# Rotary scores of an attention loop as pairs of 64-row tiles, two steps at a time, on eight Trainium2 cores

## The chip, the cores and the metric

One Trainium2 chip, all 8 cores, one launch. Every core runs the same program on its own 1,024 tokens and works out the keys and values of all 8,192 tokens for itself; the cores exchange nothing. The metric is device time in microseconds of the slowest core. In the profile PE is TensorE (PEld its weight loads), DVE VectorE, ACT ScalarE, POOL GpSimd, SP SyncE.

## What is computed

A decoder layer with three branches. The change concerns branch B, latent attention with 16 heads, whose score is a 128-deep product (nope) and a 64-deep product of rotated vectors (rotary). Cut to what matters:

```python
def apply_rope(t, cos, sin):
    t1, t2 = jnp.split(t, 2, axis=-1)
    return jnp.concatenate([t1 * cos - t2 * sin, t2 * cos + t1 * sin], axis=-1)

def latent_attention(c_q, c_kv, k_rope, cos, sin, q_norm_g, w_uq, kv_norm_g, w_ukv):
    q = (rmsnorm(c_q, q_norm_g) @ w_uq).reshape(B, S, 16, 192)
    q_nope, q_pe = jnp.split(q, [128], axis=-1)
    q_pe = apply_rope(q_pe, cos, sin)
    kv = (rmsnorm(c_kv, kv_norm_g) @ w_ukv).reshape(B, S, 16, 256)
    k_nope, v = jnp.split(kv, [128], axis=-1)
    k_pe = apply_rope(k_rope, cos, sin)            # 64 wide, shared by the heads
    s = (q_nope . k_nope + q_pe . k_pe) * 192 ** -0.5, causal mask
    return softmax(s) @ v
```

Before it the layer projects the tokens to c_q, c_kv and k_rope; after it come the gates of branch B, the memory branch, the spatial gating branch, the merge and the output projection.

## The kernel before

**Stages.** From 0 to about 415 us the latents of all tokens are computed; from 415 to 1696 us the attention loop runs; from 1696 us to the end come dense projections of 128x512 matmuls (line 312 and others). Each engine has one queue in program order, written out by hand through `sc.add(engine, ...)`; a wait is made wherever a tile or an SBUF page is read or written by another engine.

**Steps.** `steps_of` (line 675) cuts a head into 41 steps in three passes over the core's 8 query blocks (blocks 0 to 2, 3 to 5, 6 and 7), 26 steps in the first two passes (`n_ab`) and 15 in the third (`n_c`). Over 16 heads that makes 656 steps. A step has `n` query columns (384, 256 or 128) and 2, 4 or 8 key blocks of 128. `emit_qk` (line 774) issues for each key block one nope matmul (line 786: weights kT, moving qn) and then one rotary matmul (line 792: weights kpe2, moving qr), both on the full 128x128 array, and both into the two PSUM banks of the step, `sb` and `sb + 1`. Four banks (0 to 3) hold the scores of two steps. `emit_exp` (line 799) is one exponential on ACT over both banks into one of four `pT` buffers; `emit_min` (line 806) masks on DVE; `emit_pv` (line 817) multiplies with the values (line 828, matmuls of 129 columns).

**Why the rotary product is 128 deep.** kpe2 holds the 64 rotated key rows twice, at partitions 0 to 63 and 64 to 127. The head's weights give the 64 rotary query rows and, below them, the same rows with their halves swapped. `emit_qr` (line 727) multiplies all 128 rows by a table Tq (cosines above, signed sines below) in one DVE instruction straight from PSUM. The sum over 128 rows then does the addition of the rotation.

**Fill.** Between scores and values PE works on the next head's projections in units of half a bank: `q_units` (line 700; line 713), `k_units` (line 731; line 742) and `v_units` (line 749; line 762). Each pair of units uses one of two banks, 4 and 5, in turn, which DVE empties (lines 719, 728, 746, 767). In the third pass `mixed` deals out 32 units over 15 steps in the order Q, K, V of tile 0, then the rotary Q of the first half, K and V of tile 1, and so on, so that rotary Q falls on units 6, 7 and 18, 19; in the first two passes 40 units of K and V go over 25 steps.

**Order per step.** Scores of step g+1 and its exponential; mask of step g; fill; values of step g-1. `emit_final` (line 833) closes a pass: DVE normalises, PE transposes (line 850), DVE copies (line 853).

**Last head.** Without a fill in its third pass. From its 27th step SP loads 8 pieces of 512 KB (`load_stg`, line 911) and DVE scales each into hT (`scale_stg`, line 915), one per step; eight other pieces were loaded and scaled one per head in heads 1 to 8. The weight ring of the next stage has its sixth buffer at 28 KB.

Of the kernel before, what the change touches and what calls it, by code (L numbers as in the profile page):

```python
# [257 lines left out]
def build():  # L258
# [5 lines left out]
    memT = dt("memT", [P, 4096], F32, kind="ExternalInput").ap()  # L264
# [15 lines left out]
    sb = lambda name, shape, dtype: es.enter_context(nc.sbuf_tensor(name, shape, dtype))  # L280
# [73 lines left out]
    def rot(name, n):  # L354
        v = cnt_[name] % n
        cnt_[name] += 1
        return v
# [299 lines left out]
        place(("pT", i), 153 + 2 * i, 2)  # L657
    rt1 = v2(143, 512, F32)
    place("rt1", 143, 2)
    maskb = v3(161, 8, 128)  # L660
    place("maskb", 161, 2)
    on = [v3(163 + i, 3, 128) for i in range(2)]
# [8 lines left out]
    def head_weights():  # L671
        w, wr = wsh.next()
        return w.rearrange("p (k c) -> p k c", k=4), wr
# [51 lines left out]
        return units  # L725

    def emit_qr(hd, hs, b):
        sc.add("dve", lambda h: h.scalar_tensor_tensor(out=qr[hd % 2][:, hs], in0=ps[:, b, :], scalar=QSC, in1=Tq[:, hs], op0=ALU.mult, op1=ALU.mult),  # L728
               reads=pregs(b, 1) + ("Tq0", "Tq1"), writes=(("qr", hd % 2, hs.start),))

    def k_units(t, wh, wr):
        st = {}
# [38 lines left out]
    def tile_units(t, wh, wr):  # L771
        return k_units(t, wh, wr) + v_units(t, wh, wr)

    def emit_qk(s):
        sb = 2 * rot("sb", 2)
        s["sb"] = sb
        hd, n, G = s["hd"], s["n"], s["G"]
        c0, c1 = s["jl"] * 128, (s["jb"] + 1) * 128
        masked = G >= s["ja"]
        q_, r_ = qn[hd % 2], qr[hd % 2]  # L780

        def fn(h):
# [12 lines left out]
        sc.add("pe", fn, reads=tuple(sorted({("kT", ke // 4) for ke in s["kes"]})) + tuple(sorted({("kpe2", ke // 4) for ke in s["kes"]}))  # L795
               + tuple(("qn", hd % 2, o) for o in (0, 512)) + tuple(("qr", hd % 2, o) for o in (0, 512)),
               writes=pregs(sb))

    def emit_exp(s):
        w = s["n"] * len(s["kes"])  # L800
        pt = rot("pt", 4)
        s["pt"] = pt
        sb = s["sb"]
        sc.add("act", lambda h: h.activation(out=pT[pt][:, :, 0:w], in_=ps[:, sb:sb + 2, 0:w], func=AF.Exp), reads=pregs(sb), writes=(("pT", pt),))  # L804

    def emit_min(s):
        if s["G"] < s["ja"]:
            return
        k0, m, n, pt = s["kes"][0] % 8, len(s["kes"]), s["n"], s["pt"]
        for r in range(2):  # L810
            ev = pT[pt][:, r, 0:m * n].rearrange("p (i c) -> p i c", c=n)[:, :, 0:128]
            mv = maskb.rearrange("p (i r) c -> p r i c", r=2)[:, r, k0 // 2:k0 // 2 + m, :]
            sc.add("dve", lambda h, ev=ev, mv=mv: h.tensor_tensor(out=ev, in0=ev, in1=mv, op=ALU.min), reads=(("pT", pt), "maskb"), writes=(("pT", pt),))
# [87 lines left out]
    for k in range(16):  # L901
        place(("hT", k), HT_KB[k], 2)
    HT = tuple(("hT", k) for k in range(16))
    STG_KB = [32 + 4 * i for i in range(8)] + [137, 141]
    stg = [v2(kb, 1024, F32) for kb in STG_KB]
    for i in range(10):
        place(("stg", i), STG_KB[i], 4)

    def load_stg(k):
        i = 8 + k % 2 if k < 8 else k - 8  # L910
        sc.dma("sp", lambda h, sem: h.dma_start(out=stg[i], in_=xoT_d[:, k * 1024:(k + 1) * 1024]).then_inc(sem, 16), "stg%d" % i, 1, writes=(("stg", i),))

    def scale_stg(k):
        i = 8 + k % 2 if k < 8 else k - 8
        sc.add("dve", lambda h: h.scalar_tensor_tensor(out=hT(k), in0=stg[i], scalar=small[:, SM_GPRE + k:SM_GPRE + k + 1],
                                                     in1=rstd_o, op0=ALU.mult, op1=ALU.mult), reads=(("stg", i), "rstd_o", "small"), writes=(("hT", k),))

    MSC = float(512.0 ** -0.5)
    pl_z = []
    for c in range(16):  # L920
# [31 lines left out]
    for k in range(16):  # L952
        place(("ym", k), 32 + 2 * k, 2)

    def mixed(hd, wh, wr):
        a = q_units(hd, wh, wr)
        out = []
        for t in range(6):
            out += a[2 * t:2 * t + 2] + tile_units(t, wh, wr)
        return out  # L960

    pend = {}

    emit_qk(all_steps[0])
    emit_exp(all_steps[0])
    for g, s in enumerate(all_steps):
        i, hd = s["i"], s["hd"]
        if i == n_ab and hd + 1 < NHEAD:
            whn, wrn = head_weights()
            fill = mixed(hd + 1, whn, wrn)  # L970
            done, span_, base = 0, n_c, n_ab
        elif i == 0:
            if hd > 0:
                fill = []
                for t in range(6, 16):
                    fill += tile_units(t, whn, wrn)
            done, span_, base = 0, n_ab - 1, 0
        if hd == NHEAD - 1:
            if i == 0:
                wsz.prefetch(2)  # L980
            if i == n_ab:
                for k in range(8, 16):
                    load_stg(k)
                wsz.prefetch(6)
                sc.dma("pool", lambda h, sem: h.dma_start(out=v2(189, 4096), in_=memT[:, :]).then_inc(sem, 16), "memn", 1, writes=("memn",))
            if i >= n_ab + 5 and i - n_ab - 5 < 8:
                scale_stg(8 + i - n_ab - 5)
        if hd == 0 and i >= 4 and i < 12:
            sl = slice((i - 4) * 128, (i - 3) * 128)
            sc.add("dve", lambda h, sl=sl: h.reciprocal(out=rstd_o[:, sl], in_=rstd_o[:, sl]), reads=("rstd_o",), writes=("rstd_o",))  # L990
        if 1 <= hd < 9:
            if i == 0:
                load_stg(hd - 1)
            if i == n_ab:
                scale_stg(hd - 1)
        if g + 1 < len(all_steps):
            emit_qk(all_steps[g + 1])
            emit_exp(all_steps[g + 1])
        emit_min(s)
        goal = min(len(fill), -(-len(fill) * (i - base + 1) // span_))  # L1000
        while done < goal:
            fill[done]()
            done += 1
        if i == per_head - 1:
            fill, done = [], 0
        if g in pend:
            pend.pop(g)()
        for s in ([all_steps[g - 1]] if g else []) + ([s] if g + 1 == len(all_steps) else []):
            ob = emit_pv(s)
            if s["last"]:  # L1010
                pend[g + 2] = emit_final(s, ob)
    for g in sorted(pend):
        pend[g]()


    def next_pair():
        return 2 * rot("pp", 3)

    def single():
        return 6 + rot("sg", 2)  # L1020

    def proj(ws, act3, act_regs, parts=(range(16),)):
        w, wr = ws.next()
        w3 = w.rearrange("p (k c) -> p k c", k=16)
        b = next_pair()
        for ks in parts:
            sc.add("pe", lambda h, ks=ks: mm32(b, w3, act3, h, ks), reads=(wr,) + tuple(act_regs[ks.start:ks.stop]), writes=pregs(b))
        return b

    def mem_k(c):  # L1030
        w, wr = wsz.next()
# [439 lines left out]
```

## Time and profile before

| what | us |
|---|---|
| median of 3 runs | 3503.81 |
| the three runs | 3503.81, 3646.15, 3240.55 |
| profiled execution, its own time | 3240.4 |
| its span on the slowest core | 3238.5 |
| shortest span of a core in it | 3231.2 |
| outside the span | 1.9 |

The durations in this document are those of the profiled execution. Its mean granted TensorE clock is 0.988 to 0.992 of full speed on the eight cores.

### The profile page before, as it was taken

Reading aid. Unit: us, or ns where it says so; the run is one execution under the profiler, and the core shown is the slowest. Engines: PE = TensorE matmul, PEld = TensorE weight load, DVE = VectorE, ACT = ScalarE, POOL = GpSimd, SP = SyncE. Lnnn points to the kernel's source line nnn. Section 1 sums busy time; section 2 is a strip of 40 time slices with the busy share of each in tenths; the row PEclk is TensorE's granted clock in tenths of the full one; section 3 lists DMA queues with packets and bytes.
Section 4 is the critical chain, followed back from the end, with each engine's and each line's share of the span. In section 5 each row is a group of like instructions: output and inputs, shape, how many; then the busy total and the mean of one; then the engine's idle time right before and its main releaser. Section 6 shows DMA issues by size and latency. Waiting matters only on the chain.

```text
span 3238.5 us, 61861 instructions; the slowest of 8 cores (3231.2 to 3238.5 us)
## 1 busy us (share of the span) xinstructions
PE 3136.9 (97%) x25408; PEld 1926.5 (59%) x25408; DVE 1181.8 (36%) x2246; ACT 1020.9 (32%) x1211; POOL 154.0 (5%) x292
## 2 busy tenths in 40 slices
PE   5999999999999999999999998999999999999998
PEld 3555577777777777777775444444444444444443
DVE  5444454444444444444451004326143111111115
ACT  3565444444444444444442111111110000000012
POOL 1000000000000000000001110000000000000010
PEclk8999999999999999999999999999999999999999
DMA  9555300000000000000047785245443444444485
GB/s 164 97 99 89 66 8 15 15 15 15 15 15 8 8 8 8 8 8 8 16 102 119 130 135 87 46 85 98 74 81 67 76 75 78 78 75 76 78 169 156
DMA packets 49811, 208.08 MB, mean 64 GB/s; under 512 B 5888, under 2 KB 6016, under 8 KB 46336
## 3 DMA queue, kind: packets, MB, share of 16 engines
q0 software_dynamic: 41472, 174.15, 32.0%
q1 hardware_dynamic: 8064, 29.99, 3.3%
q8 instruction: 207, 3.39, 0.4%
q14 instruction: 68, 0.56, 0.1%
HBM read 369.85 MB, written 8.39 MB: 117 GB/s over the span
## 4 chain that ended last, share of the span: by engine, by line
PE 91%; DVE 3%; DMA 3%; issue 1%; ACT 1%; POOL 0%; DVEq 0%; SPq 0%; ACTq 0%; POOLq 0%
PE ps L312 24%; PE ps L1355 10%; PE ps L828 8%; PE ps L786 8%; PE ps L792 8%; PE ps L762 7%; PE ps L742 7%; PE ps L517 4%; PE ps L1407 3%; PE ps L1232 3%; DMA AR<-xaT 2%; PE ps L1141 2%; PE ps L713 1%; PE ps L1087 1%; PE ps L1038 1%
## 5 line engine op out<-in xcount | busy, mean ns | idle before, releaser
L804 ACT ACTIVATE AR<-ps 128x768 bf16<-128x768 f32 (+1 forms) x656 | 603.6, 920 | 668.7 <-PE ps L792 595.8
L312 PE MATMUL ps<-AR 128*128 128x512 bf16 x3584 | 788.3, 380 | 1.8 <-DVE AR L1179 1.8
L312 PEld LDWEIGHTS ps<-AR 128*128 128x128 bf16 x3584 | 350.2, 98 | 421.7 <-issue 5.0
L828 PE MATMUL ps<-AR 128*128 128x129 bf16 x4608 | 373.2, 221 | 8.2 <-DVE AR L767 5.2
L786 PE MATMUL ps<-AR 128*128 128x256 bf16 (+2 forms) x2176 | 358.6, 279 | 1.8 <-DVE AR L728 0.9
L792 PE MATMUL ps<-AR 128*128 128x256 bf16 (+2 forms) x2176 | 358.4, 279 | 0.0
L828 PEld LDWEIGHTS ps<-AR 128*128 128x128 bf16 x4608 | 303.5, 98 | 73.7 <-issue 10.5
L1355 PE MATMUL ps<-AR 128*128 128x512 bf16 x1536 | 340.9, 380 | 0.0
L517 PE MATMUL ps<-AR 128*128 128x512 bf16 x1024 | 268.1, 391 | 35.1 <-DMA AR<-xaT 35.1
L762 PE MATMUL ps<-AR 128*128 128x128 bf16 x4096 | 289.8, 220 | 4.6 <-DVE AR L585 3.7
L762 PEld LDWEIGHTS ps<-AR 128*128 128x128 bf16 x4096 | 259.9, 98 | 56.9 <-issue 6.9
L742 PE MATMUL ps<-AR 128*128 128x512 bf16 x1024 | 284.0, 380 | 1.9 <-DVE AR L746 1.9
L746 DVE CAST AR<-ps 128x512 bf16<-128x512 f32 x256 | 176.7, 690 | 254.0 <-PE ps L742 254.0
L1355 PEld LDWEIGHTS ps<-AR 128*128 128x128 bf16 x1536 | 150.8, 98 | 181.8 <-issue 2.1
L323 POOL DMA_DIRECT2D AR<-wts x256 | 135.7, 532 | 2567.9 <-PE ps L828 1266.9
L767 DVE CAST AR<-ps 128x512 bf16<-128x512 f32 x256 | 177.5, 693 | 219.2 <-PE ps L762 213.2
L1336 ACT ACTIVATE AR<-ps,smallc 128x1024 f32<-128x1024 f32 x48 | 53.5, 1114 | 604.4 <-PE ps L312 604.4
L792 PEld LDWEIGHTS ps<-AR 128*128 128x128 bf16 x2176 | 198.8, 98 | 54.6
L518 PE MATMUL ps<-AR 128*128 128x64 bf16 x1024 | 200.6, 196 | 0.0
L517 PEld LDWEIGHTS ps<-AR 128*128 128x128 bf16 x1024 | 102.7, 100 | 161.3 <-issue 49.9
L786 PEld LDWEIGHTS ps<-AR 128*128 128x128 bf16 x2176 | 173.5, 98 | 9.4 <-issue 2.7
L1361 DVE TENSOR_TENSOR AR<-ps,AR 128x1024 f32<-128x1024 f32 x32 | 39.2, 1225 | 375.3 <-PE ps L1355 375.3
(158 smaller groups left out, 2317.6 us busy)
## 6 DMA issues: line engine op xcount, KB each, us to landing
AR<-wts POOLq DMA_DIRECT2D x256, 512.0 KB, 5.1
AR<-xaT POOLq DMA_DIRECT2D x14, 2048.0 KB, 15.5
AR<-xoT SPq DMA_DIRECT2D x16, 512.0 KB, 4.8
AR<-xo SPq DMA_DIRECT2D x8, 1024.0 KB, 10.7
y<-AR SPq DMA_DIRECT2D x16, 512.0 KB, 6.7
AR<-xaT POOLq DMA_DIRECT2D x8, 512.0 KB, 29.8
AR<-rows SPq DMA_DIRECT2D x12, 256.0 KB, 5.7
AR<-wcA POOLq DMA_DIRECT2D x4, 576.0 KB, 16.9
```

What stands on the lines that cost most here:

```text
L312: ins = h.matmul(ps[:, out_pair_b + half, :], w3[:, k, :], act3(k)[:, half * 512:(half + 1) * 512], start=(k == 0), stop=(k == 15))
L517: h.matmul(ps[:, bank, :], xs, wca[:, k, 0:512], start=(k == 0), stop=(k == 15))
L518: ins = h.matmul(ps[:, kr, b * 64:(b + 1) * 64], xs, wca[:, k, 512:576], start=(k == 0 and (u >= NQ or b == 0)), stop=(k == 15), skip_grou ...
L742: ins = h.matmul(ps[:, b, :], wh[:, k, 256:384], ckvn[:, k, t * 512:(t + 1) * 512], start=(k == 0), stop=(k == 3))
L746: sc.add("dve", lambda h: h.tensor_copy(out=kT[:, t * 512:(t + 1) * 512], in_=ps[:, b, :]), reads=pregs(b, 1), writes=(("kT", t),))
L762: ins = h.matmul(ps[:, b, bi * 128:(bi + 1) * 128], ckvn[:, k, blk * 128:(blk + 1) * 128], wh[:, k, 384:512], start=(k == 0), stop=(k == 3))
L767: sc.add("dve", lambda h: h.tensor_copy(out=vaug[:, t * 4:(t + 1) * 4, 0:128], in_=ps[:, b, :].rearrange("p (a b) -> p a b", a=4)), reads= ...
L786: h.matmul(ps[:, sb + r, i * n:(i + 1) * n], kT[:, kb * 128:(kb + 1) * 128], q_[:, c0:c1], start=(i == 0), stop=False, skip_group_check=True)
L792: ins = h.matmul(ps[:, sb + r, i * n:(i + 1) * n], kpe2[:, kb * 128:(kb + 1) * 128], r_[:, c0:c1], start=False, stop=True, skip_group_chec ...
L804: sc.add("act", lambda h: h.activation(out=pT[pt][:, :, 0:w], in_=ps[:, sb:sb + 2, 0:w], func=AF.Exp), reads=pregs(sb), writes=(("pT", pt),))
L828: ins = h.matmul(ps[:, ob, o:o + 129], pT[pt][:, r, i * n + (j - s["jl"]) * 128:i * n + (j - s["jl"] + 1) * 128], vaug[:, kb, :], start=(k ...
L1355: ins = h.matmul(ps[:, b2 + half, :], w3[:, k, :], yfn(k)[:, half * 512:(half + 1) * 512], start=(k == 0), stop=(k == 15))
```

## The change

Five edits, all around the attention loop.

1. Rotary queries. `emit_qr` copies the PSUM bank on ACT into an SBUF tile rt0 (f32, scaled), and DVE then does four instructions of 64 partitions x 512: the lower half times sines into rt1, the upper half times cosines into rt0, and their sum written twice, to partitions 0 to 63 and 64 to 127 of qr. So qr holds the finished rotated query twice.
2. Scores. `emit_qk2` takes two steps. One PE piece issues the rotary matmuls of both steps, each 64 deep, alternately from partitions 0 to 63 (key block ke, bank sb) and 64 to 127 (key block ke+1, bank sb+1), and then the nope matmuls of the first step; a second piece issues the nope matmuls of the second step. The rotary product now opens the accumulation. Each exponential waits for its own step's piece.
3. Order. For each pair of steps: scores and exponentials of the next pair, masks of this pair, then for each of its two steps fill and values. The values of a step come after the scores of the next pair.
4. rt0 takes the place (179 KB) where hT(7) was built early, so 7 pieces are scaled in heads 1 to 7 and 9 in the last head; the late staging buffer of piece 7 lies at 28 KB, and 5 weight pieces are prefetched there in place of 6.
5. `next_pair`, `single` and `proj` move up in the file; `proj` gains two arguments that nothing here uses.

```diff
+    rt0 = v2(179, 512, F32)
+    place("rt0", 179, 2)
...
     def emit_qr(hd, hs, b):
-        sc.add("dve", lambda h: h.scalar_tensor_tensor(out=qr[hd % 2][:, hs], in0=ps[:, b, :], scalar=QSC, in1=Tq[:, hs], op0=ALU.mult, op1=ALU.mult),
-               reads=pregs(b, 1) + ("Tq0", "Tq1"), writes=(("qr", hd % 2, hs.start),))
+        o = qr[hd % 2]
+        n = hs.start
+        sc.add("act", lambda h: h.activation(out=rt0, in_=ps[:, b, :], func=AF.Copy, scale=QSC), reads=pregs(b, 1), writes=("rt0",))
+        sc.add("dve", lambda h: h.tensor_tensor(out=rt1[0:64, :], in0=rt0[64:128, :], in1=Tq[64:128, hs], op=ALU.mult), reads=("rt0", "Tq1"), writes=("rt1",))
+        sc.add("dve", lambda h: h.tensor_tensor(out=rt0[0:64, :], in0=rt0[0:64, :], in1=Tq[0:64, hs], op=ALU.mult), reads=("rt0", "Tq0"), writes=("rt0",))
+        for p0 in (0, 64):
+            sc.add("dve", lambda h, p0=p0: h.tensor_tensor(out=o[p0:p0 + 64, hs], in0=rt0[0:64, :], in1=rt1[0:64, :], op=ALU.add),
+                   reads=("rt0", "rt1"), writes=(("qr", hd % 2, n),))
...
+    def emit_qk2(pair_):
+        for s in pair_:
+            s["sb"] = 2 * rot("sb", 2)
+
+        def fn(h):
+            for s in pair_:
+                sb, n, c0, c1 = s["sb"], s["n"], s["jl"] * 128, (s["jb"] + 1) * 128
+                r_ = qr[s["hd"] % 2]
+                for i, ke in enumerate(s["kes"]):
+                    for r in range(2):
+                        kb = ke + r
+                        h.matmul(ps[:, sb + r, i * n:(i + 1) * n], kpe2[r * 64:r * 64 + 64, kb * 128:(kb + 1) * 128],
+                                 r_[r * 64:r * 64 + 64, c0:c1], start=(i == 0), stop=False, skip_group_check=True)
+            return nope(h, pair_[0])
+
+        def nope(h, s):
...
+                for i, ke in enumerate(s["kes"]):
+                    for r in range(2):
+                        kb = ke + r
+                        ins = h.matmul(ps[:, sb + r, i * n:(i + 1) * n], kT[:, kb * 128:(kb + 1) * 128], q_[:, c0:c1],
+                                       start=False, stop=True, skip_group_check=True)
+            return ins
...
+        sc.add("pe", fn, reads=tuple(rd), writes=tuple(q for s in pair_ for q in pregs(s["sb"])))
+        emit_exp(pair_[0])
+        sc.add("pe", lambda h: nope(h, pair_[1]), reads=tuple(rd), writes=pregs(pair_[1]["sb"]))
+        emit_exp(pair_[1])
...
-    STG_KB = [32 + 4 * i for i in range(8)] + [137, 141]
+    STG_KB = [32 + 4 * i for i in range(8)] + [137, 28]
...
+    NEARLY = 7
...
+    pairs = [(all_steps[q], all_steps[q + 1]) for q in range(0, len(all_steps), 2)]
+    emit_qk2(pairs[0])
+    for pi_, pr in enumerate(pairs):
+        if pi_ + 1 < len(pairs):
+            emit_qk2(pairs[pi_ + 1])
+        for s in pr:
+            emit_min(s)
+        for s in pr:
...
+            goal = min(len(fill), -(-len(fill) * (i - base + 1) // span_))
+            while done < goal:
+                fill[done]()
+                done += 1
...
             ob = emit_pv(s)
             if s["last"]:
-                pend[g + 2] = emit_final(s, ob)
+                pend.setdefault(pi_ + 1, []).append(emit_final(s, ob))
```

## Rows read from the trace of the kernel before

**Rows 1.** The page: its head, and busy time by engine.

```profile
span 3238.5 us, 61861 instructions; the slowest of 8 cores (3231.2 to 3238.5 us)
...
PE 3136.9 (97%) x25408; PEld 1926.5 (59%) x25408; DVE 1181.8 (36%) x2246; ACT 1020.9 (32%) x1211; POOL 154.0 (5%) x292
```

**Rows 2.** The page: the chain that ended last, by engine.

```profile
PE 91%; DVE 3%; DMA 3%; issue 1%; ACT 1%; POOL 0%; DVEq 0%; SPq 0%; ACTq 0%; POOLq 0%
```

**Rows 3.** Windows, the attention loop: length, PE, PEld, DVE, ACT, POOL busy, clock, DMA.

```profile
415.50:1696.10 1280.60, 1270.14 (x14329) 1011.61 (x14330) 611.85 (x1351) 604.84 (x657) 12.19 (x23) 1.00 0.08 17
```

**Rows 4.** Groups by shape: count, busy us, mean ns, idle before and its releaser.

```profile
L792 PE MATMUL ps<-AR 128*128 128x256 bf16 x1152 | 172.8, 273 | 0.0
...
L792 PE MATMUL ps<-AR 128*128 128x384 bf16 x640 | 156.3, 326 | 0.0
...
L792 PE MATMUL ps<-AR 128*128 128x128 bf16 x384 | 29.3, 219 | 0.0
...
L804 ACT ACTIVATE AR<-ps 128x1024 bf16<-128x1024 f32 x336 | 344.1, 1024 | 367.0 <-PE ps L792 338.2 <-DVE AR L813 24.0 <-PE ps L742 3.3
...
L804 ACT ACTIVATE AR<-ps 128x768 bf16<-128x768 f32 x320 | 259.4, 811 | 301.7 <-PE ps L792 257.6 <-DVE AR L813 32.1 <-DVE AR L840 11.9
```

**Rows 5.** Timeline, one step of 384 columns: start, length, engine, line, count.

```profile
1002.40 0.49 PE L786 MATMUL ps<-AR 128*128 128x384 bf16 x2
...
1003.05 0.59 PE L742 MATMUL ps<-AR 128*128 128x512 bf16 x2
...
1003.49 0.51 PE L828 MATMUL ps<-AR 128*128 128x129 bf16 x6
...
1003.77 0.15 PEld L786 LDWEIGHTS ps<-AR 128*128 128x128 bf16 x2
1003.83 0.49 PE L786 MATMUL ps<-AR 128*128 128x384 bf16 x2
```

**Rows 6.** Timeline, one step of 256 columns in the last head.

```profile
1677.17 0.60 PE L786 MATMUL ps<-AR 128*128 128x256 bf16 x4
...
1677.60 0.60 PE L792 MATMUL ps<-AR 128*128 128x256 bf16 x4
...
1678.04 0.63 PE L828 MATMUL ps<-AR 128*128 128x129 bf16 x8
...
1678.35 1.02 ACT L804 ACTIVATE AR<-ps 128x1024 bf16<-128x1024 f32 x1 [0.31 <-PE ps L792]
...
1678.50 0.60 PE L786 MATMUL ps<-AR 128*128 128x256 bf16 x4
```

**Rows 7.** Timeline, one step of 128 columns, and the fill behind it.

```profile
1667.18 0.61 PE L786 MATMUL ps<-AR 128*128 128x128 bf16 x8
...
1668.07 0.61 PE L762 MATMUL ps<-AR 128*128 128x128 bf16 x8
```

**Rows 8.** Groups by shape: a weight load, and the nearest DVE rows for `emit_qr`.

```profile
L742 PEld LDWEIGHTS ps<-AR 128*128 128x128 bf16 x1024 | 98.6, 98 | 69.9 <-issue 3.0
...
L728 DVE SCALAR_TENSOR_TENSOR AR<-ps,AR 128x512 bf16<-128x512 f32 x32 | 22.1, 692 | 51.1 <-PE ps L713 51.1
...
L1443 DVE TENSOR_TENSOR AR<-AR 128x1024 f32<-128x1024 f32 x16 | 19.6, 1226 | 2.2 <-DVE AR L1440 1.4
```

**Rows 9.** Groups on ACT from 1930 to 2060 us, where copies and exponentials alternate.

```profile
L1120 ACT ACTIVATE AR<-ps 128x512 bf16<-128x512 f32 x16 | 9.6, 597 | 38.0 <-PE ps L1114 38.0
...
L1145 ACT ACT_TABLE_LOAD x2 | 2.6, 1283 | 13.2 <-PE ps L1141 13.2
```

**Rows 10.** Timeline, the first scores of the loop.

```profile
415.64 0.48 PE L786 MATMUL ps<-AR 128*128 128x384 bf16 x2 [0.95 <-DVE AR L728]
```

**Rows 11.** Timeline, the end of the loop.

```profile
1688.62 2.48 DVE L915 SCALAR_TENSOR_TENSOR AR<-AR,smallc 128x1024 bf16<-128x1024 f32 x2 [6.26 <-DMA AR<-xoT]
...
1691.85 2.49 PE L828 MATMUL ps<-AR 128*128 128x129 bf16 x24 [2.95 <-DVE AR L813]
```

**Rows 12.** The chain in order of time, the same place: start, us, what.

```profile
1670.08 18.45 DMA AR<-xoT
```

More of the change, by code:

```diff
@@ L797, in emit_qk @@
                writes=pregs(sb))
+    def emit_qk2(pair_):
[12 more added lines that the diff above has]
+        def nope(h, s):
+            ins = None
+            if True:
+                sb, n, c0, c1 = s["sb"], s["n"], s["jl"] * 128, (s["jb"] + 1) * 128
+                q_ = qn[s["hd"] % 2]
+                for i, ke in enumerate(s["kes"]):
[4 more added lines that the diff above has]
+            return ins
+        rd = {}
+        for s in pair_:
+            for ke in s["kes"]:
+                rd[("kT", ke // 4)] = rd[("kpe2", ke // 4)] = None
+            for o in (0, 512):
+                rd[("qn", s["hd"] % 2, o)] = rd[("qr", s["hd"] % 2, o)] = None
+        sc.add("pe", fn, reads=tuple(rd), writes=tuple(q for s in pair_ for q in pregs(s["sb"])))
+        emit_exp(pair_[0])
+        sc.add("pe", lambda h: nope(h, pair_[1]), reads=tuple(rd), writes=pregs(pair_[1]["sb"]))
+        emit_exp(pair_[1])
     def emit_exp(s):
@@ L909, in load_stg @@
     def load_stg(k):
-        i = 8 + k % 2 if k < 8 else k - 8
+        i = (8 if k < 7 else 9) if k < 8 else k - 8
         sc.dma("sp", lambda h, sem: h.dma_start(out=stg[i], in_=xoT_d[:, k * 1024:(k + 1) * 1024]).then_inc(sem, 16), "stg%d" % i, 1, writes=(("stg", i),))
     def scale_stg(k):
-        i = 8 + k % 2 if k < 8 else k - 8
+        i = (8 if k < 7 else 9) if k < 8 else k - 8
         sc.add("dve", lambda h: h.scalar_tensor_tensor(out=hT(k), in0=stg[i], scalar=small[:, SM_GPRE + k:SM_GPRE + k + 1],
                                                      in1=rstd_o, op0=ALU.mult, op1=ALU.mult), reads=(("stg", i), "rstd_o", "small"), writes=(("hT", k),))
+    NEARLY = 7
     MSC = float(512.0 ** -0.5)
@@ L953, in build, with next_pair, single, proj @@
         place(("ym", k), 32 + 2 * k, 2)
+    def next_pair():
+        return 2 * rot("pp", 3)
+    def single():
+        return 6 + rot("sg", 2)
+    def proj(ws, act3, act_regs, parts=(range(16),), b=None, later=None):
+        w, wr = ws.next()
+        w3 = w.rearrange("p (k c) -> p k c", k=16)
+        b = next_pair() if b is None else b
+        for ks in parts:
+            if later is not None and ks.start > 0:
+                later.append(lambda ks=ks: sc.add("pe", lambda h: mm32(b, w3, act3, h, ks), reads=(wr,) + tuple(act_regs[ks.start:ks.stop]), writes=pregs(b)))
+                continue
+            sc.add("pe", lambda h, ks=ks: mm32(b, w3, act3, h, ks), reads=(wr,) + tuple(act_regs[ks.start:ks.stop]), writes=pregs(b))
+        return b
     def mixed(hd, wh, wr):
@@ L962, in build @@
     pend = {}
[L964 to L1008, printed above, removed]
@@ new lines, in build @@
+    pairs = [(all_steps[q], all_steps[q + 1]) for q in range(0, len(all_steps), 2)]
[6 more added lines that the diff above has]
+        for s in pr:
+            i, hd = s["i"], s["hd"]
+            if i == n_ab and hd + 1 < NHEAD:
+                whn, wrn = head_weights()
+                fill = mixed(hd + 1, whn, wrn)
+                done, span_, base = 0, n_c, n_ab
+            elif i == 0:
+                if hd > 0:
+                    fill = []
+                    for t in range(6, 16):
+                        fill += tile_units(t, whn, wrn)
+                done, span_, base = 0, n_ab - 1, 0
+            if hd == NHEAD - 1:
+                if i == 0:
+                    wsz.prefetch(2)
+                if i == n_ab:
+                    for k in range(NEARLY, 16):
+                        load_stg(k)
+                    wsz.prefetch(NEARLY - 2)
+                    sc.dma("pool", lambda h, sem: h.dma_start(out=v2(189, 4096), in_=memT[:, :]).then_inc(sem, 16), "memn", 1, writes=("memn",))
+                if i >= n_ab + 5 and i - n_ab - 5 < 16 - NEARLY:
+                    scale_stg(NEARLY + i - n_ab - 5)
+            if hd == 0 and i >= 4 and i < 12:
+                sl = slice((i - 4) * 128, (i - 3) * 128)
+                sc.add("dve", lambda h, sl=sl: h.reciprocal(out=rstd_o[:, sl], in_=rstd_o[:, sl]), reads=("rstd_o",), writes=("rstd_o",))
+            if 1 <= hd < 1 + NEARLY:
+                if i == 0:
+                    load_stg(hd - 1)
+                if i == n_ab:
+                    scale_stg(hd - 1)
+            goal = min(len(fill), -(-len(fill) * (i - base + 1) // span_))
+            while done < goal:
+                fill[done]()
+                done += 1
+            if i == per_head - 1:
+                fill, done = [], 0
+            if s is pr[0] and pi_ in pend:
+                for un in pend.pop(pi_):
+                    un()
@@ L1009, in build @@
             ob = emit_pv(s)
             if s["last"]:
-                pend[g + 2] = emit_final(s, ob)
+                pend.setdefault(pi_ + 1, []).append(emit_final(s, ob))
     for g in sorted(pend):
[L1013 to L1028, printed above, removed]
+        for un in pend[g]:
+            un()
```

## The prediction

> **What bounds the kernel now.** I read the page first: PE is busy for 97% of the span, and the chain that ended last is PE for 91% [rows 1, 2]. The windows view of the attention loop says the same of the stretch that the change touches: in 1280.6 us PE is busy 1270.1, DVE 611.9, ACT 604.8, at full granted clock [rows 3]. So time is won here only by shortening PE's queue, and lost by any wait of PE. The groups by shape give the rotary matmuls and the exponentials [rows 4]. Their means overlap (matmuls are pipelined), so the price of a matmul is read from starts in the timeline: a step of 384 columns takes from 1002.40 to 1003.05 for four, 0.1625 each; one of 256 columns from 1677.17 to 1678.04 for eight, 0.109 each; one of 128 from 1667.18 to 1668.07 for sixteen, 0.0556 each [rows 5 to 7]. All are proportional to columns: weight loads are hidden, and nothing in the steady loop is left idle.
>
> **What the rotary products cost, and as pairs.** 640 x 0.1625 + 1152 x 0.109 + 384 x 0.0556 = 104.0 + 125.6 + 21.4 = 251.0 us [rows 4 to 7]. The change leaves their number and columns as they are, but two neighbours use different halves of the array's rows and different banks. If the halves work at the same time, a pair takes the time of one, or of its two weight loads where those are longer. The closest weight loads that I find are two within 0.15, where one takes 0.098, thus 0.052 apart [rows 5, 8]. Two loads take 0.104. Then 320 x 0.1625 + 576 x 0.109 + 192 x 0.104 = 52.0 + 62.8 + 20.0 = 134.8, a gain of **116.2**. Upper end 125.5 (all halved), lower end 0 (no overlap). I take 116.2.
>
> The Trainium skill, "TensorE: Matmul & The Clock Gate", Part 3 (packing small matmuls), says that matmuls in different row groups start about 4 ns apart and run together, and gives 3.07 times for four tiles. Every matmul of this trace uses the full array, so no row here can confirm it; by 3.07 of 4 a pair would give at most 1.54 instead of 1.86, and the gain would be an estimated 88.
>
> **Changing the array's shape.** Each pair of steps goes from full-array matmuls to 64-row ones and back: 328 x 2 = 656 changes. None stands in the trace. From below: 0. From above: what PE's pipeline holds. A matmul of 256 columns is shown as 0.273 and follows its neighbour after 0.109, so 0.164 is latency that back-to-back work hides [rows 4, 6]; if the next weight load may not go ahead either, 0.098 more, 0.262 [rows 8]. Between 0 and the latency I take the middle, 0.082, because part of that latency is the way to PSUM, which a change need not wait for: 656 x 0.082 = **+53.8**. Ends: 0 and +171.9.
>
> **Rotating the queries.** One DVE instruction of 0.692 becomes an ACT copy (nearest: 0.597) and four DVE instructions of 512 elements in f32. Two rows bound one: half of 1.226 is 0.61, and 0.692 for 512 elements from PSUM; I take 0.69 [rows 8, 9]. A handoff between engines costs 0.15 (the second 256-column group ends at 1678.20, its exponential starts at 1678.35) [rows 6], and I use it between dependent DVE instructions too. A burst is 0.60 + 0.15 + 4 x 0.69 + 3 x 0.15 = 3.96 from the start of the copy, 32 times. Busy time, +19 us on ACT and +66 on DVE, is covered by their idle halves [rows 3]. Copies among exponentials need no table loads: 16 copies and 2 loads where both alternate [rows 9].
>
> But DVE's queue is in order, and behind the burst stands the cast of K that frees the bank which the next-but-one bank user (units 12, 13 after rotary units 6, 7) needs. With unit = 0.43, values = 0.46, next pair's scores = 0.44 + 0.87 + 2 changes = 1.47 [rows 5, 6]: where the rotary unit is in the pair's first step, ACT still has both exponentials (free 1.75 after the last score), and the bank is free at 1.75 + 3.96 + 0.15 + 0.69 = 6.55. PE is there after 0.43 + 0.43 + 0.46 + 0.86 + 0.46 + 1.47 + 0.43 = 4.54: a wait of 2.0. The other three positions (either half, either step of the pair) give by the same count about 0.8, 0 and 0.9. Mean 0.9, 30 bursts: **+27**; ends 0 and +60.
>
> At the loop's start nothing covers it. Scores began 0.14 after the last L728 [rows 10]. Now the first half's burst, the second half's nope cast and the second burst queue on DVE; my count from the copy at about 412.84: 3.96 + 0.69 + 0.15 + 4 x 0.69 + 3 x 0.15 gives 420.85, handoff 0.15, against 415.64: **+5.3**.
>
> **Two steps at a time.** The rotary matmuls of the next pair write all four banks, so they wait for both exponentials. From the end of the first step's scores: ACT 0.15 + 2 x 0.811 + 0.15 = 1.92 in steps of 384 columns; PE meanwhile has the second scores 0.325, values 2 x 0.34, fill 3.2 units x 0.43 = 1.38, in all 2.39 [rows 4, 5]. Covered by 0.47. In the third pass 0.15 + 2 x 1.024 + 0.15 = 2.35 stands against 0.44 + 0.92 + 1.83 = 3.19. Covered by 0.84 [rows 4, 6]. In the last head's third pass there is no fill: a cycle is rotary 0.44 + changes 0.16 + first scores 0.44 + 2.35 = 3.39, PE's own work 0.44 + 0.87 + 0.92 + 0.16 = 2.39; 1.0 lost in 7 pairs, 7.0. The old order lost 2.95 at the same place to a mask queued behind a scaling that waited for xoT [rows 11]; slower steps let that landing through. Net **+4.0**. The masks are issued ahead of the fill and have the scores of a whole pair as cover; dropped cover would cost one mask, under 1 us.
>
> **The rest costs nothing.** The ninth late load makes the last landing about 18.45 / 8 = 2.3 later [rows 12]; the lengthened steps hide it (2.3 if not). Load 5 of the weight ring waits on POOL's queue for the scaling of piece 7, in front of loads 6 to 8; it is needed some 30 us later. The ninth scaling on DVE, about 1.3 us, falls in its idle time. Moving `proj` emits nothing.
>
> **Sum.** -116.2 + 53.8 + 27.0 + 5.3 + 4.0 = -26.1. Against the profiled execution's own time, 3240.4 (span 3238.5 and 1.9 outside): **3214**, 0.8% less. That execution agrees with the lowest of the three runs (3240.55) and lies 8% under their median, 3503.81; my number is for an execution like the profiled one. About 2% is what a measurement of this kernel can tell from no change: 3176 and 3305 are the bounds.
>
> **Rivals.**
> A, the forecast: 3214, own range 3185 to 3245. Chance 0.40.
> B, cheap changes: 0.02 each, 13 us, and bank waits half as long. -116.2 + 13 + 13.5 + 9.3 = -80, 3160. For it: weight loads already run ahead of matmuls here. Against: nothing shows that they do across a change. 0.24.
> C, a full drain: PE waits out 0.164 at each change. -116.2 + 107.6 + 36.3 = +27.7, 3268. For it: the latency is in the trace. 0.13. The Trainium skill, "TensorEngine Tiling (Array Packing)", Key Properties, states that changing the tiling mode drains TensorE; no row here shows it, and it is this rival that it speaks for.
> D, slower: the drain with the next weight load behind it, 0.262 at each change. -116.2 + 171.9 + 36.3 = +92, 3332. Its place is the first matmul of lines of a new shape; it decides once a change costs more than (116.2 - 36.3) / 656 = 0.122. 0.09.
> E, the halves don't overlap, so that the change doesn't do what it says: 0 + 53.8 + 36.3 = +90, 3330. For it: no pair in the trace. 0.07.
> F, the cover of 0.47 between exponentials and the next pair fails, by 0.2 in each of 328 pairs: +66, 3280. Against: both margins above. 0.07.
>
> **How the numbers follow.** Faster by over 2% is most of B (0.18) and the low end of A (0.06): 0.24. Slower by over 2% is D, E and the upper tails of C and F: 0.19. The rest, 0.57, is within 2%. The range goes from B's low side to C and F with their margins, 3145 to 3300, and leaves D, E and some of B outside, 2 in 10.
>
> **What would show it.** Starts of the rotary matmuls: pairs a few ns apart, and 0.16 / 0.11 / 0.10 from pair to pair for 384 / 256 / 128 columns (E: evenly spaced as before). The gap between the last full-array matmul and the first 64-row one, and back, above their spacing: 0.08 each (B 0.02, C 0.16, D 0.26). Idle of K or Q units before DVE's casts, near 27 us in total. ACT as releaser of PE only in the last head. First scores near 421 us. I am wrong if the loop is shorter than 1210 us or longer than 1310, or if any gain or loss lies outside 405 to 1700 us.

## The result, and the profile after

| what | before | changed |
|---|---|---|
| profiled execution, its own time, us | 3240.4 | 3226.7 |
| its span on the slowest core | 3238.5 | 3225.2 |
| median of the 10 runs of each | 3336.97 | 3227.50 |
| lowest of them | 3238.94 | 3226.11 |
| ratio of undisturbed runs, 95% interval | | 0.996 [0.9946, 0.9973] |

Some executions of any kernel here ran with one die or both at a lower granted clock, up to 3794 us; medians mix them in, ratios leave them out. The change makes the kernel 0.4% faster, about 13 us. The prediction was 0.8% and 26 us.

The page of the changed kernel, head, busy time by engine and the chain that ended last, against [rows 1, 2]:

```profile
span 3225.2 us, 61660 instructions; the slowest of 8 cores (3219.8 to 3225.2 us)
...
PE 3093.9 (96%) x25408; PEld 1806.5 (56%) x25408; DVE 1237.1 (38%) x2342; ACT 1004.1 (31%) x1243; POOL 153.2 (5%) x292
...
PE 88%; DVE 5%; issue 3%; ACT 3%; DMA 2%; DVEq 0%; POOL 0%; SPq 0%; ACTq 0%; POOLq 0%
```

PE still bounds the kernel, but DVE, ACT and "issue" now hold 11% of the chain where they held 5%. The windows view of the loop, from the first scores to the first matmul of the next stage (columns as in [rows 3]):

```profile
422.54:1683.70 1261.16, 1221.72 (x14328) 888.49 (x14329) 663.10 (x1441) 585.97 (x687) 12.13 (x23) 0.99 0.08 18
```

The loop is 19.1 us shorter: 1280.3 us from its first scores to the first matmul of the next stage before (the window of [rows 3] is 0.3 wider), 1261.2 now. The two views count 1280.6 - 1270.1 = 10.5 us without PE before and 1261.2 - 1221.7 = 39.4 now: part of what the matmuls gave went into waits. The loop begins 6.9 us later (422.54 against 415.64 [rows 10]); 5.0 of that lie between the first query matmul and the first scores (5.10 before, 10.10 now), the other 1.9 are in the first stage, which starts that matmul anywhere from 407.7 to 412.4 on the eight cores. After the loop the two kernels differ by 1 us.

One pair of steps of 384 columns in the timeline of the changed kernel (line 873 values, 818 rotary, 830 nope, 750 fill), the counterpart of [rows 5]:

```profile
1001.77 0.51 PE L873 MATMUL ps<-AR 128*128 128x129 bf16 x6
1002.21 0.11 PEld L818 LDWEIGHTS ps<-AR 64*128 64x128 bf16 x4
1002.21 0.50 PE L818 MATMUL ps<-AR 64*128 64x384 bf16 x4
1002.64 0.44 PEld L830 LDWEIGHTS ps<-AR 128*128 128x128 bf16 x4 [0.32 <-issue]
1002.64 0.82 PE L830 MATMUL ps<-AR 128*128 128x384 bf16 x4
```

From the first rotary matmul to the first nope matmul pass 0.43 us, one change of shape included, where four rotary matmuls took 0.65 before. The two of a rotary pair start 4 ns apart (the median of all pairs, in the table below). Six value matmuls of 0.056 should end the values' turn at 2.11, and the first rotary one starts at 2.21: 0.10 for the change of shape. On the way out two pairs of 0.1625 would end at 2.54 and nope starts at 2.64: 0.10 again. The rows at 1002.21 and 1002.64 show something else: the first weight load of the new shape starts together with its first matmul (4 ns before it in the median of all entries and of all exits), where within a stream loads start ahead, as at 1003.77 and 1003.83 in [rows 5].

Start-to-start times worked out from all matmul records of the changed loop after 430 us, ns:

| between | 384 columns | 256 | 128 |
|---|---|---|---|
| the two of a rotary pair | 4 | 4 | 4 |
| one pair to the next | 173 | 109 to 120 | 56 to 67 |
| last of a pair to nope | 255 | 202 | 148 |
| values to rotary (0.056 without a change) | 153 | 152 | 153 |

What PE waits for between 430 and 1640 us (waited for: us, times, longest); the kernel before has 5.2 for a cast and nothing of the others:

```profile
PE ps L715 <- DVE AR L754: 10.0, 15, 0.8
PE ps L750 <- DVE AR L754: 5.2, 8, 0.6
PE ps L770 <- ACT AR L732: 3.7, 7, 0.5
PE ps L818 <- ACT AR L849: 3.4, 8, 0.4
PE ps L895 <- DVE AR L885: 2.9, 8, 0.7
```

Among the waiting lines L715 are the query units, L750 K's, L770 V's, L818 the rotary matmuls, L895 the transposes at a pass's end. What they wait for is L754, the cast of K, L732, the copy of the rotary query on ACT, L849, the exponentials, and L885, the normalisation on DVE. One such wait in the timeline of the changed kernel:

```profile
1036.33 1.47 DVE L736 TENSOR_TENSOR AR<-AR 64x512 bf16<-64x512 f32 x2
...
1037.83 0.69 DVE L754 CAST AR<-ps 128x512 bf16<-128x512 f32 x1
...
1038.67 0.59 PE L715 MATMUL ps<-AR 128*128 128x512 bf16 x2 [0.84 <-DVE AR L754]
```

The cast of K stands behind the last two instructions of the rotation, and the next query unit stands behind the cast.

### The profile page after: what moved, and what is told of

It reads as the page before. It is cut to its first block, busy times and chain, and to the rows that moved or that the text cites. A ratio compares the mean times of both kernels' runs of the same rounds, so it can differ in the third digit from the quotient of the medians.

```text
span 3225.2 us, 61660 instructions; the slowest of 8 cores (3219.8 to 3225.2 us)
## 1 busy us (share of the span) xinstructions
PE 3093.9 (96%) x25408; PEld 1806.5 (56%) x25408; DVE 1237.1 (38%) x2342; ACT 1004.1 (31%) x1243; POOL 153.2 (5%) x292
## 4 chain that ended last, share of the span: by engine, by line
PE 88%; DVE 5%; issue 3%; ACT 3%; DMA 2%; DVEq 0%; POOL 0%; SPq 0%; ACTq 0%; POOLq 0%
PE ps L312 24%; PE ps L1405 10%; PE ps L830 8%; PE ps L873 7%; PE ps L770 7%; PE ps L750 6%; PE ps L818 5%; PE ps L517 4%; PE ps L1457 3%; PE ps L1282 3%; PE ps L715 2%; PE ps L1191 2%; DMA AR<-xaT 1%; PE ps L1137 1%; PE ps L1088 1%
## 5 line engine op out<-in xcount | busy, mean ns | idle before, releaser
L849 ACT ACTIVATE AR<-ps 128x768 bf16<-128x768 f32 (+1 forms) x656 | 568.4, 919 | 655.1 <-PE ps L830 541.7
L312 PEld LDWEIGHTS ps<-AR 128*128 128x128 bf16 x3584 | 350.2, 98 | 421.3 <-issue 4.4
L873 PEld LDWEIGHTS ps<-AR 128*128 128x128 bf16 x4608 | 302.8, 98 | 71.1 <-issue 6.2
L830 PE MATMUL ps<-AR 128*128 128x256 bf16 (+2 forms) x2176 | 309.5, 281 | 0.0
L770 PE MATMUL ps<-AR 128*128 128x128 bf16 x4096 | 290.1, 220 | 8.0 <-DVE AR L585 3.7
L750 PE MATMUL ps<-AR 128*128 128x512 bf16 x1024 | 284.5, 381 | 7.1 <-DVE AR L754 7.0
L770 PEld LDWEIGHTS ps<-AR 128*128 128x128 bf16 x4096 | 255.2, 98 | 52.6 <-issue 15.0
L754 DVE CAST AR<-ps 128x512 bf16<-128x512 f32 x256 | 176.9, 691 | 220.5 <-PE ps L750 217.9
L1405 PEld LDWEIGHTS ps<-AR 128*128 128x128 bf16 x1536 | 150.8, 98 | 181.7 <-issue 1.9
L830 PEld LDWEIGHTS ps<-AR 128*128 128x128 bf16 x2176 | 172.1, 98 | 113.7 <-issue 80.8
L818 PE MATMUL ps<-AR 64*128 64x256 bf16 (+2 forms) x2176 | 183.3, 279 | 16.9 <-ACT AR L849 10.8
L517 PEld LDWEIGHTS ps<-AR 128*128 128x128 bf16 x1024 | 103.7, 101 | 163.7 <-issue 55.1
L858 DVE TENSOR_TENSOR AR<-AR 128x128 bf16<-128x128 bf16 (+2 forms) x544 | 142.7, 280 | 33.5 <-ACT AR L849 4.1
```

The costliest lines, as they stand in the source:

```text
L517: h.matmul(ps[:, bank, :], xs, wca[:, k, 0:512], start=(k == 0), stop=(k == 15))
L750: ins = h.matmul(ps[:, b, :], wh[:, k, 256:384], ckvn[:, k, t * 512:(t + 1) * 512], start=(k == 0), stop=(k == 3))
L754: sc.add("dve", lambda h: h.tensor_copy(out=kT[:, t * 512:(t + 1) * 512], in_=ps[:, b, :]), reads=pregs(b, 1), writes=(("kT", t),))
L770: ins = h.matmul(ps[:, b, bi * 128:(bi + 1) * 128], ckvn[:, k, blk * 128:(blk + 1) * 128], wh[:, k, 384:512], start=(k == 0), stop=(k == 3))
L818: h.matmul(ps[:, sb + r, i * n:(i + 1) * n], kpe2[r * 64:r * 64 + 64, kb * 128:(kb + 1) * 128], r_[r * 64:r * 64 + 64, c0:c1], start=(i == ...
L830: ins = h.matmul(ps[:, sb + r, i * n:(i + 1) * n], kT[:, kb * 128:(kb + 1) * 128], q_[:, c0:c1], start=False, stop=True, skip_group_check= ...
```

## The experiments

The theory after the result: the pairs halve the rotary time fully (125.5 us), each of 656 changes of shape costs about 0.105 (69 us), and the rest of the gain goes into waits that the rotation and the order cause. The rivals: a change costs nothing and the gap is a semaphore wait; the halves hardly overlap; the order of two steps is what costs.

**The order alone.** `emit_qr` as before (its lines are left out below), rotary products 128 deep, everything else as changed.

```diff
-                        h.matmul(ps[:, sb + r, i * n:(i + 1) * n], kpe2[r * 64:r * 64 + 64, kb * 128:(kb + 1) * 128],
-                                 r_[r * 64:r * 64 + 64, c0:c1], start=(i == 0), stop=False, skip_group_check=True)
+                        h.matmul(ps[:, sb + r, i * n:(i + 1) * n], kpe2[:, kb * 128:(kb + 1) * 128],
+                                 r_[:, c0:c1], start=(i == 0), stop=False, skip_group_check=True)
```

> The changed kernel with its new order, but the rotary products 128 rows deep again and the queries rotated by the one DVE instruction straight from PSUM. Theory A (the changed kernel halves the rotary time by 125.5 us, pays about 0.105 us for each of 656 changes of array shape, and about 25 us for waits behind the rotation): here all three are gone and only the order of two steps at a time is left, which costs in the last head (about 7 us of waits of PE for ACT, and a tail some 2 us longer): 3245 to 3252 us, no gap at the entry of rotary matmuls, waits in heads 0 to 14 under 5 us. Rival B (the order itself is what costs, because the next pair's products wait for both exponentials in every head): 3265 us or more, with ACT as releaser of PE in every head.

Measured: ratio to the kernel before 1.0039 [0.9997, 1.0081], lowest run 3250.5. Two cores entered the loop 17 us late in its profile (first stage), so the loop itself is compared, on core 4, which did not. Its windows view:

```profile
418.10:1708.18 1290.08, 1260.74 (x14125) 1010.79 (x14330) 604.89 (x1352) 568.79 (x657) 12.13 (x23) 1.00 0.08 17
```

All that PE waits for there from 430 to 1640 us:

```profile
PE ps L812 <- ACT AR L843: 3.6, 8, 0.7
PE ps L889 <- DVE AR L879: 1.4, 7, 0.2
```

The loop is 9.8 us longer than before (1290.1 against 1280.3; some 200 of its matmul records are missing, so its PE busy time is not read). Where the excess lies, I worked out from the starts of the rotary matmuls in the two traces, two heads at a time. From the third head to the fourteenth two heads take 160.95 to 161.23 us, against 161.01 to 161.02 before: the 5.0 us of waits above stand in for those that the old order had (5.2 for a cast). The first two heads are 1.0 us longer, the last two 6.4, and from the last rotary matmul to the next stage it is 2.4 more. So the order is free where there is fill, costs some 9 us at the loop's end, and rival B falls. And there is no gap at the entry: with this same order the first rotary matmul starts 0.056 behind the last of the values, and nope 0.163 behind a rotary matmul of 384 columns.

**Four changes of shape.** The second step's rotary matmuls moved behind the first step's nope matmuls.

```diff
-        def fn(h):
-            for s in pair_:
+        def rope(h, which):
+            for s in which:
...
+        def fn(h):
+            rope(h, pair_[:1])
             return nope(h, pair_[0])
+
+        def fn2(h):
+            rope(h, pair_[1:])
+            return nope(h, pair_[1])
...
-        sc.add("pe", lambda h: nope(h, pair_[1]), reads=tuple(rd), writes=pregs(pair_[1]["sb"]))
+        sc.add("pe", fn2, reads=tuple(rd), writes=pregs(pair_[1]["sb"]))
```

> The changed kernel with the rotary matmuls of the second step moved behind the first step's nope matmuls, so that each pair of steps has four changes of array shape in place of two: 656 more. Same matmuls, same waits declared for the first piece. Theory A (0.105 us a change): +69 us less a few us of waits that longer steps absorb, 3285 to 3297 us. Rival C (a change costs nothing by itself, the gap seen at the entry is a semaphore wait for the exponentials): under 3235 us. Rival D (0.164, the whole latency of a matmul): 3335 us.

Measured: 1.0105 [1.0043, 1.0166], lowest run 3279.8, 54 us over the changed kernel's. A pair of steps in the timeline of core 7 (line 837 nope):

```profile
1000.80 0.34 PE L818 MATMUL ps<-AR 64*128 64x384 bf16 x2
1001.07 0.50 PE L837 MATMUL ps<-AR 128*128 128x384 bf16 x2
1001.50 0.34 PE L818 MATMUL ps<-AR 64*128 64x384 bf16 x2
1001.77 0.50 PE L837 MATMUL ps<-AR 128*128 128x384 bf16 x2
```

The loop on that core, windows view:

```profile
423.99:1735.64 1311.65, 1291.16 (x14329) 863.94 (x14329) 663.87 (x1441) 587.27 (x687) 12.13 (x23) 0.99 0.08 17
```

In 1.07 to 1.50 two nope matmuls of 0.1625 leave 0.10, in 1.50 to 1.77 one pair leaves 0.11. The loop grew by 50.5 us, while the time without PE fell from 39.4 to 20.5. So matmuls hold 50.5 + 18.9 = 69.4 us more, for 656 changes: **0.106 each**. The total came in below my range, since longer steps absorbed 19 us of waits and not "a few". There is no exponential to wait for between a nope matmul and the next rotary one, so the gap is the change itself (rival C of the expectation falls), and the price at the entry is the same behind matmuls of 129, 256 and 384 columns (0.153 - 0.056, 0.205 - 0.109, 0.258 - 0.163: 0.095 to 0.097). Whether it is a drain, the weight load that doesn't start ahead, or both, no run here separates.

**Both neighbours on one half.** The same numbers lie in both halves, so only the place changes.

```diff
-                        h.matmul(ps[:, sb + r, i * n:(i + 1) * n], kpe2[r * 64:r * 64 + 64, kb * 128:(kb + 1) * 128],
-                                 r_[r * 64:r * 64 + 64, c0:c1], start=(i == 0), stop=False, skip_group_check=True)
+                        h.matmul(ps[:, sb + r, i * n:(i + 1) * n], kpe2[0:64, kb * 128:(kb + 1) * 128],
+                                 r_[0:64, c0:c1], start=(i == 0), stop=False, skip_group_check=True)
```

> The changed kernel with both neighbouring rotary matmuls taken from partitions 0 to 63 (the other half holds the same numbers), so that they share rows of the array and nothing can run side by side; number, size and changes of shape stay. Theory A (the halves overlap fully): +125.5 us, less a few us of waits that vanish as the steps lengthen: 3335 to 3353 us, rotary starts 0.163 / 0.109 / 0.056 apart for 384 / 256 / 128 columns. Rival E (64 rows alone are cheaper, overlap does little): under 3290 us.

Measured: 1.0296 [1.0241, 1.0352], lowest run 3335.8. Two steps of 256 columns, one group of eight rotary matmuls:

```profile
1000.33 1.04 PE L818 MATMUL ps<-AR 64*128 64x256 bf16 x8
1001.31 1.05 PE L830 MATMUL ps<-AR 128*128 128x256 bf16 x8
```

Eight in 0.98, less one change, is 0.109 each: the full time of a 256-column matmul. From one start to the next but one it is 325, 218 and 112 ns for 384, 256 and 128 columns, against 173, 109 to 120 and 56 to 67 in the changed kernel. A 64-row matmul is no cheaper than a full one; the whole gain is the overlap (rival E falls). From values to rotary the starts are still 0.153 apart and from rotary to nope 0.255 at 384 columns, as in the changed kernel: the gap belongs to the 64-row shape and not to running side by side. The loop is 109.5 us longer, with 24 us without PE in place of 39: 125 us of matmul time.

**Rotations dealt out.** The four DVE instructions of a rotation, one behind each of the next four fill units, in heads 1 to 15.

```diff
+    late = []
     def emit_qr(hd, hs, b):
...
-        sc.add("dve", lambda h: h.tensor_tensor(out=rt1[0:64, :], in0=rt0[64:128, :], in1=Tq[64:128, hs], op=ALU.mult), reads=("rt0", "Tq1"), writes=("rt1",))
+        late.append(lambda: sc.add("dve", lambda h: h.tensor_tensor(out=rt1[0:64, :], in0=rt0[64:128, :], in1=Tq[64:128, hs], op=ALU.mult), reads=("rt0", "Tq1"), writes=("rt1",)))
...
+        while hd == 0 and late:
+            late.pop(0)()
...
+                owed = len(late)
                 fill[done]()
                 done += 1
+                if owed:
+                    late.pop(0)()
```

> The changed kernel with the four DVE instructions of each rotation dealt out, one behind each of the next four fill units, in heads 1 to 15 (head 0 as before). Theory A (K's cast queued behind the burst on DVE makes PE wait for a bank): PE's waits for L754 (about 15 us) and most of those for L885 (4 us) go, those for ACT (L732, L849; about 7 us) stay: 3205 to 3213 us. Rival F (the waits are for the banks and come from the pair order, not from the burst): 3222 us or more.

Measured: 0.9905 [0.986, 0.9951], lowest run 3207.4, within the range. What PE waits for from 430 to 1640 us:

```profile
PE ps L822 <- ACT AR L853: 4.2, 9, 0.9
PE ps L774 <- ACT AR L734: 3.7, 7, 0.5
PE ps L899 <- DVE AR L889: 2.5, 8, 0.3
PE ps L822 <- issue: 0.2, 1, 0.2
```

Its loop, windows view:

```profile
423.47:1666.30 1242.83, 1218.49 (x14328) 888.46 (x14329) 664.12 (x1441) 585.08 (x687) 12.14 (x23) 0.99 0.08 18
```

Both rows for the cast of K, 15.2 us as idle, are gone, and the loop is 18.3 us shorter (idle is counted from a matmul's modelled end, which lies after the start of a follower that is not late, so each wait costs more than its idle). The waits for ACT stay, as expected. Those of the transposes for the normalisation, of which I expected most to go, stay too, 2.5 us in place of 2.9: the burst was not their cause.

**Queries early.** Head 0's query units before tiles 3 to 5.

```diff
     for t in range(6):
+        if t == 3:
+            for u in q_units(0, wh0, wr0):
+                u()
         for u in tile_units(t, wh0, wr0):
             u()
...
-    for u in q_units(0, wh0, wr0):
-        u()
```

> The changed kernel with head 0's query projections issued before the K and V units of tiles 3 to 5 in place of after them. Theory A (at the loop's start PE is idle 6.05 us behind the two rotations, and pays again because its clock falls to 1.2 GHz for the first scores: starts 0.32 apart where 0.163 is usual): the idle of 6 us becomes one of at most 2.5 us spread over DVE's casts, the first scores run at 2.4 GHz; from the first query matmul to the first matmul of the next stage 6 to 9 us less than in the changed kernel, of the 20 us before the loop about 3.5 more lie behind the query matmuls. 3218 to 3222 us. Rival G (the stretch is bound by DVE's queue whatever the order): within 1.5 us of the changed kernel.

Measured: 0.9966 [0.9946, 0.9986], lowest run 3225.3: a miss. PE's idle moved and did not go, as its timeline shows:

```profile
407.31 1.89 PE L715 MATMUL ps<-AR 128*128 128x512 bf16 x8 [1.01 <-DVE AR L754]
...
413.91 1.86 PE L750 MATMUL ps<-AR 128*128 128x512 bf16 x4 [2.68 <-DVE AR L721]
...
421.74 0.50 PE L818 MATMUL ps<-AR 64*128 64x384 bf16 x4
...
425.71 0.50 PE L818 MATMUL ps<-AR 64*128 64x384 bf16 x4 [2.71 <-ACT AR L849]
```

The first scores do run at 2.4 GHz here (four rotary matmuls in 0.50 at 421.74), but K's matmuls at 413.91, after 2.68 us of idle, take 1.86 for four, where four take 1.02 at 417.83. From the V unit of tile 2 (405.24 here, 404.47 in the changed kernel) to the first scores 16.5 us pass in place of 18.1. DVE's queue holds this order up too, with two bursts of 3 us among casts of 0.69; whether every order would be held up is not shown, as only these two ran. I had left out that the second rotation's copy waits for the first rotation's tile. The second group of scores waits 2.71, against 2.39 in the changed kernel, where the first ran at the lower clock: that wait doesn't come from the clock.

**Last scalings behind the loop.** Pieces 13 to 15 scaled after the last values.

```diff
-                if i >= n_ab + 5 and i - n_ab - 5 < 16 - NEARLY:
+                if i >= n_ab + 5 and NEARLY + i - n_ab - 5 < 13:
...
+    for k in range(13, 16):
+        scale_stg(k)
```

> The changed kernel with the scalings of the last three late pieces moved behind the loop, so that no mask of the last head stands behind a scaling that waits for xoT. Theory A (the 3.42 and 1.97 us of waits for masks at the loop's end are mostly that queue): from the last score to the first matmul of the next stage 10.6 us become about 7, and 3223 to 3225 us in all. Rival H (the masks wait for the last exponentials anyway, or the scalings are then missed by the next stage): no change beyond 1 us.

Measured: 0.9952 [0.9939, 0.9966], lowest run 3223.8. The stretch from the last score to the next stage, 7.8 to 10.8 us on the cores of the changed kernel, is 6.2 to 6.5 on four cores here and 7.9 to 8.7 on three; on the slowest it is 10.5, because there pieces 10 to 12 landed late and the masks stood behind those, as its timeline shows:

```profile
1674.55 1.28 DVE L960 SCALAR_TENSOR_TENSOR AR<-AR,smallc 128x1024 bf16<-128x1024 f32 x1 [3.44 <-DMA AR<-xoT]
1676.40 2.57 DVE L960 SCALAR_TENSOR_TENSOR AR<-AR,smallc 128x1024 bf16<-128x1024 f32 x2 [0.57 <-DMA AR<-xoT]
1678.89 2.14 DVE L858 TENSOR_TENSOR AR<-AR 128x256 bf16<-128x256 bf16 x6
1679.72 2.76 PE L873 MATMUL ps<-AR 128*128 128x129 bf16 x24 [4.88 <-DVE AR L858]
```

The lowest run lies within the 3223 to 3225 that I expected, but this doesn't show the mend: the interval holds the changed kernel's 0.996. Four cores show that masks behind waiting scalings are the cause there, the mend is too small for the slowest, and the kernel's time is that of its slowest core.

**All three.** The last three edits together.

> The changed kernel with all three mends: rotations dealt out, head 0's queries early, last scalings behind the loop. Theory A, by addition: 3207.4 (rotations dealt out) less 6 to 9 less 3 to 4: 3194 to 3199 us, 1.3% under the kernel before. Rival (the mends share one cause, so that they don't add): 3203 us or more.

Measured: 0.99 [0.9879, 0.9922], lowest run 3202.6. It beats the kernel before by 1.0% and the changed one by 0.7%, and lies 4 to 9 us over what I expected, since two of the mends gave nearly nothing alone. By the intervals it can't be told from the rotations dealt out alone (0.9905).

## Why the prediction was off

The direction, the bound and the mechanism were right, and the time is inside the range; the gain came in at half. The step that failed is the price of a change of array shape, taken at 0.082 us and measured at 0.105. The cost of the last head was mis-sized too, at 4.0 us and measured at 9. Point by point, in us:

| step | forecast | measured |
|---|---|---|
| rotary pairs | -116.2 | -125.5 |
| 656 changes of shape | +53.8 | +68.6 |
| banks behind the rotation, heads 0 to 14 (measured: all waits there, net) | +27 | +24 |
| queries of head 0, to the first scores | +5.3 | +5.0 |
| after the first scores | 0 | +4 |
| last head, third pass and tail | +4.0 | +9 |
| sum | -26.1 | -15 |

The measured column is worked out from starts in the two traces of the slowest cores, and its 125.5 is the full halving, which the run with both neighbours on one half bears out with 125; it gives -15 where the spans differ by -13.3, because the first stage took 1.9 more.

**Pairs.** I bounded a pair by two weight loads 0.052 apart, read from full-array loads in a stream. That was no limit of the loads: there they follow matmuls that start 0.0556 apart. Half-array loads of a pair go together: four of them in 0.11 in the changed kernel's row at 1002.21. So 128-column pairs take 0.056 and not 0.104, and the term is the upper end that I gave, 125.5.

**Changes of shape.** The total of rotary and nope matmuls and of the entries behind values fell by 56.9; with 125.5 gained, 68.6 were paid, 0.105 for each change. The step that was mis-sized is "I take the middle, 0.082": the value lies between the ends that I gave, but 0.023 too little in 656 places is 15 us, more than the whole error of the sum. The trace of before had no row for it, and a bound of that width should have weighed more in a forecast of 26 us. The total came out better than this step alone, because the pairs gave 9 us more than forecast. Rivals B and D are out (0.02 and 0.262), and so is C (0.164). What I held for B, that weight loads run ahead of matmuls, doesn't hold across a change (the rows at 1002.21 and 1002.64). The Trainium skill, "TensorEngine Tiling (Array Packing)", Key Properties, names a drain; the fixed 0.10 agrees that a change costs time, but it is less than the 0.164 that I had taken for a full one, and the runs don't show what it consists of. The Trainium skill, "TensorE: Matmul & The Clock Gate", Part 3, has packed matmuls start about 4 ns apart; the traces agree, 4 ns, and a steady stream of pairs gained the full factor of two here, more than the 1.54 that I had estimated from its 3.07.

**Banks.** The wait that I foretold is where I foretold it (the next-but-one user of a bank, behind K's cast: query units 12 and 13 after the first burst of a head, K units after the second), 0.5 to 0.8 us of idle, once or twice a head, and dealing the burst out took it away. Its size is 18 us by that run, and not 27. The measured 24 holds other waits as well: all waits of heads 0 to 14 cost some 32 us, less the 8 that the old order lost behind its transposes, and my reading that nothing in the steady loop was idle had missed those 8. Of the rest, V units that wait for the rotation's copy on ACT are 3.7 us of idle in 7 waits (L770 behind L732). I had ACT as releaser of PE only in the last head. So 24 near 27 is in part luck.

**The last head.** The cycle without fill takes 3.39, as forecast, in the changed kernel's timeline:

```profile
1658.18 0.61 PE L818 MATMUL ps<-AR 64*128 64x256 bf16 x8 [0.71 <-ACT AR L849]
...
1661.57 0.61 PE L818 MATMUL ps<-AR 64*128 64x256 bf16 x8 [0.88 <-ACT AR L849]
```

The last digit is luck: rotary matmuls with their changes take 0.54 of it (0.60 forecast), from there to the first exponential 0.77 (0.59), two exponentials 1.94 (2.05).

What failed is "slower steps let that landing through". In the tail of the changed kernel:

```profile
1675.22 1.28 DVE L960 SCALAR_TENSOR_TENSOR AR<-AR,smallc 128x1024 bf16<-128x1024 f32 x1 [0.23 <-DMA AR<-xoT]
1676.42 0.68 DVE L858 TENSOR_TENSOR AR<-AR 128x256 bf16<-128x256 bf16 x2
1677.02 2.47 DVE L960 SCALAR_TENSOR_TENSOR AR<-AR,smallc 128x1024 bf16<-128x1024 f32 x2
1677.24 1.03 PE L873 MATMUL ps<-AR 128*128 128x129 bf16 x8 [3.42 <-DVE AR L858]
```

The ninth load moved the landing on as well, the masks again stand behind scalings, and the wait is 3.42 and 1.97 where it was 2.95 [rows 11]. I said what is late next (the landing, 2.3) and then hid it behind steps whose number I had not checked against it. The run of the order alone has the same 9 us at the loop's end, so they come with the order and the late pieces, and not with the pairs or the rotation.

**After the first scores.** PE had been idle 6.05 us, and the first scores ran at 1.2 GHz (four rotary matmuls in 0.82, against 0.50; the mean granted clock from 424 to 436 us is 0.74); the second group then waited for ACT's table load and two exponentials. The timeline:

```profile
422.54 0.82 PE L818 MATMUL ps<-AR 64*128 64x384 bf16 x4 [6.05 <-DVE AR L736]
...
427.15 0.82 PE L818 MATMUL ps<-AR 64*128 64x384 bf16 x4 [2.39 <-ACT AR L849]
```

I had counted the delay and not what follows it. Rivals E and F are out: the halves overlap, and in heads 0 to 14 the cover of 0.47 held but for 0.4 us in every second head.

## What to carry to other kernels

A product 64 deep is worth pairing on the array's halves when each change of shape is paid by enough columns: here a change cost 0.105 us and a pair of n columns gave n / 2400 us, so one entry and exit (0.21 us) needs more than some 500 paired columns, and only the grouping of two steps (768 to 1,024 columns saved against two changes) made it pay. What prepares the data for such a trick is part of its price: four instructions in one burst on an in-order queue cost PE 18 us although DVE is half idle, and issued one at a time behind other work they cost nothing that the trace shows. When several small mends rest on a queue that is full, check each alone before adding them up.

## What the runs showed of the hardware

- Two 64-row matmuls on different halves, into different banks, start 4 ns apart, and pairs of 256 columns follow each other after 109 to 120 ns; on the same half two take 218 ns, the time of two full ones.
- Half-array weight loads of a pair overlap as well: four in 0.11 us, where two full-array ones take 0.15 in [rows 5].
- Across a change of shape weight loads don't start ahead: the first starts 4 ns before its matmul, in both directions.
- A change between full-array and 64-row matmuls costs 0.095 to 0.11 us, in either direction; at the entry it is the same behind 129, 256 and 384 columns.
- After 6.05 us of idle PE came back at 1.2 GHz; the first four rotary matmuls took 0.82 us, and at 430.54 six value matmuls took 0.51, the full rate, again.
